# Bringing k into token order by DMA transposes in a bidirectional mLSTM block

**Profiler page.** The page is one execution under the profiler, slowest core; times in us unless marked ns, Lnnn a source line. Parts: engine busy times, 40 slices in busy tenths (PEclk is TensorE's granted clock), DMA queues, the critical chain, the costliest instruction groups (busy, mean ns, idle before and its releaser), DMA issues.

```text
span 1858.1 us, 34727 instructions; the slowest of 8 cores (1844.5 to 1858.1 us)
## 1 busy us (share of the span) xinstructions
PE 1745.6 (94%) x10290; PEld 929.8 (50%) x10290; DVE 903.5 (49%) x2421; ACT 769.9 (41%) x1656; POOL 466.8 (25%) x659
## 2 busy tenths in 40 slices
PE   4899999999999999998779999999999999999986
PEld 3445555656555444443333456556565554444432
DVE  5346757576574311113661676675756642111134
ACT  4555555555543211113444555555554432111122
POOL 3102213031232033323550031220302221332234
PEclk9999999999999999999999999999999999999999
DMA  8420301213112724425771111030130163433246
GB/s 193 94 35 1 47 13 24 32 21 53 23 25 28 87 23 46 46 23 125 237 227 16 21 25 24 13 47 13 24 47 13 24 67 48 46 34 35 23 136 226
DMA packets 142642, 106.20 MB, mean 57 GB/s; under 512 B 70144, under 2 KB 129664, under 8 KB 142464
## 3 DMA queue, kind: packets, MB, share of 16 engines
q0 software_dynamic: 127920, 51.42, 24.0%
q1 hardware_dynamic: 14544, 52.57, 8.9%
HBM read 138.62 MB, written 16.78 MB: 84 GB/s over the span
## 4 chain that ended last, share of the span: by engine, by line
PE 82%; DMA 5%; DVE 4%; issue 4%; POOL 2%; ACT 2%; SPq 0%; POOLq 0%; DVEq 0%; ACTq 0%
PE ps_u L363 33%; PE ps_b L363 22%; PE ps_n L363 12%; PE ps_p L363 6%; PE ps_s L363 5%; DMA xin<-x 3%; PE ps_y L363 3%; DVE yo L1111 1%; DVE diag L896 1%; DMA wv<-w_in 1%; PE ps_n L598 1%; PE ps_s L478 1%; PE ps_y L418 1%; POOL rso L1261 1%; POOL yo L1266 1%
## 5 line engine op out<-in xcount | busy, mean ns | idle before, releaser
L363 PE MATMUL ps_u<-xT,wqk 128*128 128x512 bf16 x1024 | 243.4, 384 | 10.6 <-ACT qkt L673 7.1
L363 PE MATMUL ps_b<-wog,xT 128*128 128x512 bf16 x1024 | 241.9, 379 | 0.0
L1242 POOL TENSOR_TENSOR mgT<-tA,tB 128x512 bf16<-128x512 f32 x64 | 80.8, 1263 | 324.8 <-DVE tB L1098 324.8
L1199 POOL TENSOR_SCALAR cbf<-cst,gx 128x512 bf16<-128x512 f32 x120 | 83.2, 694 | 308.2 <-DVE cst L966 282.5
L363 PE MATMUL ps_u<-qkpre,diag 128*128 128x512 bf16 x640 | 158.6, 381 | 1.6 <-ACT qkt L673 0.8
L363 PEld LDWEIGHTS ps_u<-xT,wqk 128*128 128x128 bf16 x1024 | 96.7, 99 | 110.9 <-issue 17.8
L363 PEld LDWEIGHTS ps_b<-wog,xT 128*128 128x128 bf16 x1024 | 96.8, 98 | 102.0
L698 ACT CAST qkpre<-ps_u 128x512 bf16<-128x512 f32 x128 | 75.0, 587 | 144.7 <-PE ps_u L363 144.7
L966 DVE SCALAR_TENSOR_TENSOR cst<-cst,gx,ps_p 128x512 f32<-128x512 f32 x168 | 125.6, 747 | 13.8 <-DVE ktok L1021 2.8
L1096 DVE SCALAR_TENSOR_TENSOR tA<-tA,ps_u 128x512 f32<-128x512 f32 x32 | 22.0, 689 | 184.6 <-ACT tA L673 184.6
L1021 DVE COPY ktok<-ps_s 128x256 bf16<-128x256 bf16 x128 | 37.2, 291 | 150.3 <-PE ps_s L478 149.2
(11 more groups left out here) (211 smaller groups left out, 3417.2 us busy)
## 6 DMA issues: line engine op xcount, KB each, us to landing
xin<-x SPq DMA_DIRECT2D x32, 512.0 KB, 7.9
xre<-x SPq DMA_DIRECT2D x32, 512.0 KB, 4.6
y<-yo SPq DMA_DIRECT2D x32, 512.0 KB, 3.0
wqk<-w_in POOLq DMA_DIRECT2D x16, 512.0 KB, 7.4
wog<-w_in POOLq DMA_DIRECT2D x16, 512.0 KB, 7.4
w<-w_in POOLq DMA_DIRECT2D x32, 256.0 KB, 5.4
wv<-w_in POOLq DMA_DIRECT2D x8, 512.0 KB, 5.6
wza<-w_in POOLq DMA_DIRECT2D x8, 512.0 KB, 5.7
```

The source lines that it names most:

```text
L363: ins = e.matmul(out, l, r, start=(i == 0), stop=(i == n - 1))
L1199: e.tensor_scalar(cbf[:, (t + 1) % 2, :, 0:256], cst32[:, m % 2, :, :], gxs(GS, 0, h, t + 1), 1.0, ALU.mult, ALU.mult).then_inc(g_cf, 1)
L1242: e.tensor_tensor(mgT[:, oc, g * 512:(g + 1) * 512], tA[:, k, :], tB[:, k, :], ALU.add).then_inc(g_mg, 1)
```

**Old kernel.**

- runs of the kernel (median; all): 1857.53 us (1852.91, 1857.53, 1858.64)
- span of the profiled execution, slowest core: 1858.1 us
- spans of the eight cores: 1844.5 to 1858.1 us
- mean granted clock of TensorE: 0.988 to 0.992
- TensorE busy: 1745.6 us (94%)
- VectorE busy: 903.5 us (49%)
- ScalarE busy: 769.9 us (41%)
- GpSimd busy: 466.8 us (25%)
- chain of work that ended last: PE 82%, DMA 5%, DVE 4%, issue 4%, POOL 2%, ACT 2%
- DMA queues: software-driven 51.42 MB (24.0% of 16 engines' span), hardware-driven 52.57 MB (8.9%)

**Computes.**

```python
# x: [16, 2048, 1024] f32; 4 heads of 256; chunks of 128 tokens
h = rms_norm(x, norm_pre_g)
u_a, z_a, q, k, v, o, z_b, gates, g_a, g_b = split(h @ w_in)       # w_in: [1024, 9232]
q, k = split(silu(centred_depthwise_conv(concat([q, k]), conv_qk_w, conv_qk_b)))   # width 5

# one direction of the mLSTM, chunkwise; run forward and, on flipped tokens, backward
kw = kc * exp(w_end - m_chunk)                       # k scaled, token by token
c_chunk = einsum('bhcld,bhcle->bhcde', kw, vc)       # sum over the tokens of a chunk
n_chunk = sum(kw, axis=3)
C_t = keep * C_{t-1} + add * c_chunk                 # scan over chunks, likewise n
num = (q k^T * d) v + inter_scale * (q C_{t-1})
den = rowsum(q k^T * d) + inter_scale * (q n_{t-1})
h_dir = num / max(|den|, exp(-m_t))

hb = rms(h_fwd + h_bwd) * norm_g
y_b = hb * sigmoid(o) * silu(z_b)
y_a = mixed_pooling(u_a) * pool_scale * silu(z_a)
merged = sigmoid(g_a + b0) * (y_a @ w_pp) + sigmoid(g_b + b1) * (y_b @ w_pm)
y = x + rms_norm(merged @ w_out, norm_post_g)
```

**Change tried.** In pass 1 the two TensorE transposes into `ps_s` and VectorE's copy to `ktok` are taken out. SyncE, which so far issued only the loads of x and the stores of y, issues for each head and each group of four tiles two DMA transposes (one for each half of the 256 channels) from `qkt` to `ktok`, both in on-chip memory: 64 in all, 128 channels x 512 tokens each. They are issued in the order of g = 0, 1, 2, 3. Each waits for ScalarE's write of its k unit, and from a sequence's second head on for the forward scaling of the previous head's tiles in the same place. TensorE and VectorE wait in pass 1 for a group's two transfers when they come to the group's last tile; that comes first, since pass 1 goes backwards. `ps_s` is no longer used in pass 1, and the waits that guarded it go.

```diff
@@ in SyncE's program
+            def k_tokens(H, g):
+                if H == 0:
+                    e.wait_ge(a_set, 1)
+                elif H % NH > 0:
+                    e.wait_ge(v_ks, n_pp(H - 1, True, min(4 * g + 3, NT - 2)) + 1)
+                for j in range(2):
+                    e.wait_ge(a_un, H * NU + place(H, ("C", 2 + j, g)) + 1)
+                    e.dma_start_transpose(out=ktok[:, 4 * g:4 * g + 4, j * 128:(j + 1) * 128],
+                                          in_=qkt[H % 2][:, 2 + j, g * 512:(g + 1) * 512]).then_inc(kt_ld[g], 16)
+
             for sq in range(NSEQ):
                 more = sq + 1 < NSEQ
+                for h in range(NH):
+                    for g in range(NG):
+                        k_tokens(sq * NH + h, g)
                 e.wait_ge(p_f2, (sq + 1) * 8 * NG)
@@ TensorE, pass1
-                    if i == 0:
-                        e.wait_ge(a_un, H * NU + place(H, ("C", 3, NG - 1)) + 1)
-                        e.wait_ge(v_sp, 2 * NT * H)
-                        if h == 0:
-                            e.wait_ge(a_v0, (sq + 1) * NT)
-                            e.wait_ge(v_v0, (sq + 1) * NT)
-                    e.wait_ge(v_kt, H * NT + i)
-                    out = ps_s.bitcast(BF16)
-                    for j in range(2):
-                        ins = e.transpose(out[:, j * 128:(j + 1) * 128], kt[:, 2 + j, tc_], identb[:, :])
-                    ins.then_inc(p_kt, 1)
+                    if i == 0 and h == 0:
+                        e.wait_ge(a_v0, (sq + 1) * NT)
+                        e.wait_ge(v_v0, (sq + 1) * NT)
                     if h + 1 < NH:
                         unit(H + 1, i)
...
-                    e.wait_ge(v_kt, H * NT + i + 1)
+                    if t % 4 == 3:
+                        e.wait_ge(kt_ld[t // 4], 32 * (H + 1))
@@ TensorE, scores
-                if t == 0:
-                    e.wait_ge(v_kt, (H + 1) * NT)
@@ VectorE, pass1
-                    e.wait_ge(p_kt, H * NT + i + 1)
-                    e.tensor_copy(ktok[:, t, :], ps_s.bitcast(BF16)[:, 0:256]).then_inc(v_kt, 1)
-                    e.wait_ge(v_kt, H * NT + i + 1)
+                    if t % 4 == 3:
+                        e.wait_ge(kt_ld[t // 4], 32 * (H + 1))
```

More of the change, by code:

```diff
@@ L287, in build @@
         g_zero = sem("g_zero"); v_dg = sem("v_dg"); p_un = sem("p_un"); a_un = sem("a_un")
-        p_b = sem("p_b"); a_b = sem("a_b"); p_kt = sem("p_kt"); v_kt = sem("v_kt"); v_ks = sem("v_ks")
+        p_b = sem("p_b"); a_b = sem("a_b"); kt_ld = [sem("kt_ld%d" % i) for i in range(NG)]; v_ks = sem("v_ks")
         p_nn = sem("p_nn"); v_nn = sem("v_nn"); p_pp = sem("p_pp"); v_pp = sem("v_pp"); a_cb = sem("a_cb"); g_cf = sem("g_cf")
@@ L458, in pass1 @@
                 H = sq * NH + h
-                kt = qkt[H % 2]
                 for i in range(NT):
```

**Forecast.** TensorE was taken to bound pass 1. From 1857.5 us, 14 us for transposes and 3 us for waits came off, giving 1840.5, taken as 1842 us; range 1833 to 1866 us.

**After the run.** The edit saved 1.5% of the run time.

| | before | after |
|---|---|---|
| median of the runs | 1856.19 us (1852.91 to 1858.64) | 1828.22 us (1826.0 to 1831.88) |
| ratio, 95% interval | | 0.9847 [0.9829, 0.9864] |
| span of the profiled execution, slowest core | 1858.1 us | 1826.5 us |
| TensorE busy, that core | 1745.6 us | 1728.6 us |
| VectorE busy, that core | 903.5 us | 859.2 us |

The changed kernel is 28 us faster.

What follows compares the result with a forecast made beforehand.

Steps and rivals of the forecast that it cites:

- a pair of transposes costs 0.11 us, not twice 219 ns: TensorE in pass 1: each removed pair gives back 0.11 us, all on the path; 128 pairs give 14 us.
- TensorE bounds pass 1: Pass 1, 335 to 376 us: TensorE busy 39.98 of 41.00 us, VectorE 21.46 us, matmuls back to back.
- the transfers are not waited for by TensorE: Head of pass 1: 64 added transfers of 128 KB, 2 to 4 us each, no wait expected.
- The slower outcome at 1940 us: Transfers before pass 1: at 10 us each, heads wait and the kernel is 83 us slower; slower given 0.20.
- the term for the waits: TensorE's waits, 5.5 us for ktok and 2.7 us for ksc: perhaps 3 of these 8 us go.
- the copy's 0.29 us overlap the unit's matmuls and give nothing: VectorE's copy to ktok in pass 1: its 0.29 us run beside the unit's matmuls, so removing it gains nothing.
- VectorE's lighter load as such: Rival stated after the result: VectorE's 37 us less work counts, wherever the copy stands; no chance given.

**Why the prediction was right in its direction and wrong in its size.**

**The main cause.** Pass 1 had a loop over two engines: TensorE transposed a tile of k, VectorE copied it out, then scaled it, and TensorE took the scaled tile in the same step. The change took both links, transpose and copy, out of the loop. The kernel went from 1856.19 to 1828.22 us (ratio 0.9847 [0.9829, 0.9864]). "The passes" below is the time from the first matmuls that take `ktok` (the `ewb` pair, one in each step) to the last, summed over the eight first passes of a core: they shrank from 337.9 to 310.0 us, by 27.9. With the transposes put back for TensorE to do, and nobody reading them, half of the gain went (ratio to the kernel before 0.9924, passes 13.0 us longer). The other half, 14.9 us, was TensorE waiting for the copy and what came after it. It could be had without a DMA transpose: with the transposes one tile ahead and the diagonal builds spread over four steps the old kernel was 16 us faster (ratio 0.9914 [0.9886, 0.9942]).

The prediction gave 1842 us with a range of 1833 to 1866 us; 1828.22 us lies 5 us below that range. Of the 1857.5 us it took off 14 us for TensorE's transposes and 3 us for waits, and then added 1.5 us for which it gives no reason.

**Right: a pair of transposes costs 0.11 us, not twice 219 ns.** The sum for 128 pairs was 14 us; putting them back lengthened the passes by 13.0 us over the 120 steps from first to last, 0.108 us a step.

**Right in part: TensorE bounds pass 1.** It does, as what it no longer had to do came off the time. But the prediction took "busy 39.98 of 41.00 us" to mean that the matmuls run back to back, and the very step that it read had a wait in it: the matmuls that take `ksc` started 0.31 us behind the `ewb` pair (353.95 and 354.26 us), where 0.06 us is enough.

**Right: the transfers are not waited for by TensorE.** The prediction expected 2 to 4 us from issue to landing; it was 2.4 us on the median, and no row of TensorE's waits names them. The last transfer of a head landed 7.3 us or more before the first matmul that takes `ktok` (6.2 us on the tightest core); the prediction had 12 us for a pair of transfers from its start, and in head 2 the pair took 3.8 us (issued from 194.92, landed at 198.67 us). The longest transfer took 10.9 us, well before its tile was wanted; VectorE waited once for a transfer, 5.1 us, in the second sequence's first head and some 21 us before TensorE came to that tile, which cost nothing. The slower outcome at 1940 us needed 10 us for each. The Trainium skill, DMA: Bandwidth & Descriptors, section Latency and other measured facts, gives the DMA transpose an effective 261 GB/s in a case with a non-contiguous middle dimension; by that an estimate for moving 128 KB is 0.5 us. The trace's 2.4 us from issue to landing is nearly five times that, as it holds more than the moving: SyncE's issuing instruction alone takes 1.2 us of it. The 2.4 us decide when a tile is there; how much of the rest is transfer this case does not show.

**Wrong: the term for the waits, put at 3 us, was 14.9 us.** The prediction took the 5.5 us for `ktok` and 2.7 us for `ksc` from the list of waits as all that TensorE lost, and let 3 of these 8 go. Two things were wrong in that.

- The list of waits is shorter than what was lost: 8 us listed for `ktok` and `ksc` (and 2.0 us at the same matmuls under "issue"), 16.5 us lost. That is 337.9 us for the passes against the 323.0 us with the unread transposes, less 1.6 us of waits that were still in these. In a step with five matmuls in its unit before, the `ewb` pairs stood 2.59 us apart with no idle time listed on TensorE; with the same work and the copy out of the loop it took 2.33 us. Of the 0.25 us lost, the drawn length of the `ewb` pair covers 0.14: it is listed at 0.20 us, and the next matmul can start 0.06 us behind its start. The other 0.11 us, from its drawn end to the next matmul, are a gap too short for the list. Starts that are compared from step to step show both, durations and lists of waits do not.
- Nearly all of the waits went, 14.9 of 16.5 us, not 3 of 8. The largest part was a place in VectorE's order: 20 builds of diagonal matrices, 3.34 us, stood in front of one copy in six of eight heads, and TensorE needed that tile. Spreading only these builds made the old kernel 8 us faster (ratio 0.9956 [0.9936, 0.9976]; passes 9.6 us shorter). Moving the tile to a transfer that lands far ahead leaves only the scaling behind the builds. That takes the wait away in four of the six heads; in the first head of each sequence, whose steps are shorter, TensorE still waits 0.9 us for the scaling.

**Wrong: "the copy's 0.29 us overlap the unit's matmuls and give nothing".** It was judged from a unit's length against the copy alone. The loop is longer than the copy: in a short step of before, one with five matmuls in its unit, the transposes start at 355.35, the copy at 355.73 and the scaling at 356.19 us; the scaling ends at 356.48, and the matmul that takes it starts 0.36 us later, at 356.84. Such a distance stands at other waits for a scaling too: 0.35 us behind the builds of before (220.61 and 220.96 us), 0.26 us in the changed kernel's first head (117.15 and 117.41 us). So the loop takes 1.49 us, and TensorE's own work in it is 0.11 us of transposes, 1.08 us of unit and 0.06 us of the `ewb` pair, 1.25 us. The missing 0.24 us are the wait. A unit of eight matmuls takes 1.73 us and hides the loop. The short steps, those behind them and the first steps made up the 6.9 us of waits that spreading the builds did not take.

**Not the cause: VectorE's lighter load as such.** With a copy of the same shape back in each step of VectorE, for which no other engine waits, the changed kernel kept its gain (ratio 0.9848 [0.9823, 0.9874]; passes 1.4 us longer, all of it behind the builds). What counted was that TensorE's next matmul hung on the copy.

Four figures of the prediction stand in none of the rows that it names; the trace of the kernel before has them: a transpose listed at 219 ns, the scaling 0.47 us behind the copy (353.14 and 353.61 us), the forward scaling of tile 14 done at 197.67 us, and the first head's first transposes at 108.13 us.

**What to carry to other kernels.**

- On an engine that bounds a stage, price waits by the distance from start to start of the same instruction in successive steps, and compare short steps with long ones and the odd step with its neighbours; a list of idle times leaves out what a drawn length covers, and gaps that are short.
- When an operation is taken out of a loop over two engines, add to its own cost everything that stood in the other engine's queue in front of it. Here that was worth as much as the work removed, and a transpose one tile ahead with the long builds split would have caught it too.
- A DMA transpose can stand in for a transpose and its copy where the tile is made well before it is wanted; with 2.4 us to landing it was never on the path here.

**What the hardware showed.**

- A copy on VectorE with a dependent operation behind it costs more than its length: the scaling started 0.46 to 0.47 us after the copy that it waited for (355.73 and 356.19 us), but 0.14 us after the copy that it did not wait for (215.19 and 215.33 us). The copies differ in their source (PSUM, and the on-chip memory that holds `ktok`), so not all of that need be the dependence; the profile puts 0.18 us of it down to the wait. A copy of 0.22 us from on-chip memory that the next operation waits for stands in the changed kernel's gates, and there the next one starts 0.33 us behind it, so 0.19 us later than without a wait:

```profile
89.27 0.22 DVE L931 COPY g_mp<-g_mn 128x120 f32<-128x120 f32 x1
...
89.60 0.29 DVE L932 TENSOR_TENSOR g_r<-g_mp,ps_p 128x128 f32<-128x128 f32 x1
```

- 64 DMA transposes of 128 x 512 in bf16 took 2.4 us from issue to landing on the median (2.3 to 10.9 us on core 1, up to 13.0 us on another), from on-chip memory to on-chip memory, beside weight loads that landed as before (7.4 us for `wog` in both). SyncE's issuing instruction took 1.2 us of that. The Trainium skill, DMA: Bandwidth & Descriptors, section DMA Transpose (X-bar), says that a plain DMA transpose is issued from SyncE or ScalarE only; here all came from SyncE, and the hardware-driven queue grew from 14544 to 49360 packets. The same section warns that two transposing streams in flight together can corrupt each other. No run here has more than one.
